# Two cross attentions: the products with the values for 512 queries at once, from operands split in two, in place of 128 queries at a time in float32

## Chip, core and metric

The kernel runs on one core of a Trainium2 chip. The metric is the device time of one execution in microseconds (us). Five engines work beside each other, each through its own list of instructions in order, and meet by semaphores: TensorE (PE, its weight loads PEld), VectorE (DVE), ScalarE (ACT), GpSimd (POOL) and SyncE (SP), which issues most transfers.

## What is computed

Two transformer layers over 1024 tokens of width 1024, float32 throughout. Each layer has a mixer, a cross attention to 256 memory tokens and a gated feed-forward part. The change touches the cross attentions alone; both have this form (the second has other weights and norms around it):

```python
def cross_attention(hn, mn, w_xq, w_xkv, w_xo):
    q = (hn @ w_xq).reshape(Bsz, S, N_XHEADS, DH_X)        # S = 1024, 4 heads of 256
    kv = mn @ w_xkv                                        # mn: 256 memory tokens
    k = kv[..., :D_MODEL].reshape(Bsz, M, N_XHEADS, DH_X)
    v = kv[..., D_MODEL:].reshape(Bsz, M, N_XHEADS, DH_X)
    s = jnp.einsum('bshd,bmhd->bhsm', q, k).astype(jnp.float32) * (DH_X ** -0.5)
    p = jax.nn.softmax(s, axis=-1).astype(v.dtype)
    o = jnp.einsum('bhsm,bmhd->bshd', p, v).reshape(Bsz, S, D_MODEL)
    return o @ w_xo
```

## The kernel before

Everything is kept transposed: features on the 128 partitions, tokens along the row. A large product is made in three passes from operands that are split into a high part (type fp32r) and the low rest: high by high, high by low, low by high. The arrays `act_hi` and `act_lo` hold the activations so split, `w_hi` and `w_lo` a block of weights; ACT makes a high part by a copy, DVE the low part by a subtraction. In the program's names `products` is the PSUM array `G` and `others` the PSUM array `N` (two times 1024 columns each), `work` is `W` (22 tiles of 128x1024), `tmp` is `TMP` (4 such tiles), and `small` holds a softmax's maxima, sums and reciprocals.

A cross attention goes through its 1024 queries in 8 chunks of 128. For a chunk c:

- ACT copies the queries of the chunk out of `W` into a buffer of `TMP` (`stage`).
- PE makes the scores of 4 heads against 256 memory tokens in float32 (`scores`, 8 products with 256 columns) into one of two slots, `N[:, 0]` or `G[:, 1]`.
- DVE takes the maxima and negates them (`largest`), ACT takes the exponentials head by head and their sums (`exps`), DVE multiplies by the reciprocals of the sums (`probs`).
- PE turns the probabilities by 8 transposes into `N[:, 1]`, ACT copies them to `TMP` (`pT`), and PE makes the products with the values in float32 (16 products with 128 columns) into `G[:, 0]`.
- ACT writes the high part of the result to `act_hi`, DVE the low part to `act_lo` (`low_part`).

The order is written out by hand. On PE a round is: transposes of c, scores of c + 2, values products of c. On DVE it is: probabilities of c + 1, maxima of c + 2, low part of c. The first two chunks' scores lie in the queries' last weight block, and beside chunks 6 and 7 PE starts on the first half of the first tile of the output weights (`half_part`: products with `w_hi` and `w_lo`, 512 columns each). The queries lie in tiles 10 to 17 of `W`, the values in 8 and 9 (first attention) or 18 and 19 (second), the keys in 20 and 21. A semaphore such as `xa_probs` counts the chunks for which a step is done; `XA0` is where the second attention's counts start.

Of the kernel before, what the change touches and what calls it, by code (L numbers as in the profile page):

```python
# [131 lines left out]
XA0 = {"1": 0, "2": NCH}  # L132
Y1_PARTS = [(0, None), (1, None), (4, 0), (5, 0), (6, 0), (7, 0), (4, 1), (5, 1), (6, 1), (7, 1), (2, None), (3, None)]
# [132 lines left out]
def program(nc, ap):  # L266
    ctx = ExitStack()
    with ctx:
# [90 lines left out]
        queries = W[:, 10:18, :]  # L359

# [38 lines left out]
        half_slot = lambda name, u: Nf[:, 0:HALF] if (name, u) == ("xo2", 0) else \  # L399
# [514 lines left out]
        def _(pe):  # L914
# [397 lines left out]
            def cross(x):  # L1312

                qs = [TMP[:, n, :].rearrange("p (k t) -> p k t", k=KT) for n in (0, 3)]
                score_slots = [Nf[:, 0:T], G[:, 1, :]]
                p_, pT = TMP[:, 1, :], TMP[:, 2, :].rearrange("p (k t) -> p k t", k=KT)

                def scores(c, slot):
                    pe.wait_ge(s("xa_q_staged"), c + 1 + XA0[x])
                    for h in range(NH):  # L1320
                        for k in range(2):
                            last = pe.matmul(score_slots[slot][:, MEM * h:MEM * (h + 1)], qs[slot][:, 2 * h + k, :],
                                             keys[:, 2 * h + k, :], start=(k == 0), stop=(k == 1))
                    last.then_inc(s("xa_scores"), 1)

                def chunk(c, slot, ahead=True, beside=None):
                    pe.wait_ge(s("xa_probs"), c + 1 + XA0[x])
                    for n in range(8):
                        last = pe.transpose(N[:, 1, n * P:(n + 1) * P], p_[:, n * P:(n + 1) * P], ident)
                    last.then_inc(s("xa_turned"), 1)  # L1330
                    if ahead:
                        scores(c + 2, slot)
                    if beside:
                        beside()
                    pe.wait_ge(s("xa_pT"), c + 1 + XA0[x])
# [5 lines left out]
                    last.then_inc(s("xa_out"), 1)  # L1341

                def chunks():

                    out, b = Nf[:, 0:HALF], BLOCK0["xo" + x]
                    pe.wait_ge(s("evacuated"), PROD0["xo" + x])
# [4 lines left out]
                    chunk(NCH - 2, 0, False, lambda: half_part(b, out, 0, (0, 1)))  # L1351
                    chunk(NCH - 1, 1, False, lambda: half_part(b, out, 0, (2, 3)))
                    return half_part(b, out, 0, (4, 5, 6, 7))

                return scores, chunks
# [427 lines left out]
            def attention(x):  # L1783
                scores, chunks = cross(x)
                attended = s("xa_o_lo"), NCH + 1 + XA0[x]

                def last_query(b, p):
# [5 lines left out]
                    scores(0, 0)  # L1793
                    half_part(b, G[:, p % 2, HALF:T], 1, range(4, 8)).then_inc(s("product_quarters"), 2)
                    scores(1, 1)

                def first_out():

                    chunks()
                    pe.wait_ge(*attended)  # L1800
                    half_part(BLOCK0["xo1"], Nf[:, HALF:T], 1, range(8)).then_inc(s("product_quarters"), 4)
# [8 lines left out]
                else:  # L1810
                    b, p = BLOCK0["q2"], PROD0["q2"]
                    for u in range(16):
                        beside = {0: lambda: half_total("pm", 1), 1: lambda: half_total("q2", 0), 9: lambda: half_total("q2", 1)}.get(u)
                        if u == 15:
                            pe.wait_ge(s("block_moved"), 32 * BLOCKED + 128)
                            scores(0, 0)
# [3 lines left out]
                    scores(1, 1)  # L1820
                    chunks().then_inc(s("product_quarters"), 4)
# [47 lines left out]
        def _(act):  # L1869
# [242 lines left out]

            def cross(x):
                qs = [TMP[:, n, :].rearrange("p (k t) -> p k t", k=KT) for n in (0, 3)]
                score_slots = [Nf[:, 0:T], G[:, 1, :]]
                pr, pT = TMP[:, 1, :], TMP[:, 2, :]
                queries_c = queries.rearrange("p k (c t) -> p k c t", t=CH)
# [4 lines left out]
                def exps(c, slot):  # L2122

                    act.wait_ge(s("xa_negmax"), c + 1 + XA0[x])
                    for h in range(NH):
                        last = act.activation(pr[:, h * MEM:(h + 1) * MEM], score_slots[slot][:, h * MEM:(h + 1) * MEM],
                                              ACT.Exp, bias=small[:, 4 + 12 * slot + h:5 + 12 * slot + h],
                                              accum_out=small[:, 8 + h:9 + h])
                    last.then_inc(s("xa_exps"), 1)

                def chunk(c, slot, ahead=3):

                    act.wait_ge(s("xa_turned"), c + 1 + XA0[x])
                    act.activation(pT, N[:, 1, :], ACT.Copy).then_inc(s("xa_pT"), 1)
                    if ahead:
                        exps(c + 1, 1 - slot)
                    if ahead == 3:
                        stage(c + 3, 1 - slot)
                    act.wait_ge(s("xa_out"), c + 1 + XA0[x])
                    apart()  # L2140
                    act.activation(hic[:, :, c, :], G[:, 0, :].rearrange("p (k t) -> p k t", k=KT), ACT.Copy)\
                       .then_inc(s("xa_o_hi"), 1)

                act.wait_ge(s("evacuated"), PROD0["q" + x] + 8)
                stage(0, 0)
                stage(1, 1)
                exps(0, 0)
                stage(2, 0)
                act.wait_ge(s("evacuated"), PROD0["xo" + x])
                with act.Fori(0, NCH // 2 - 2) as i:  # L2150
                    for n in range(2):
                        chunk(i * 2 + n, n)
                for c in range(NCH - 4, NCH):
                    chunk(c, c % 2, min(3, NCH - 1 - c))
# [173 lines left out]
            roots("q1")  # L2328
            cross("1")
# [266 lines left out]
            def in_halves(stage, post, nxt, gain, last_high, made=0):  # L2596
# [51 lines left out]
                for u in range(done + 1, last_high + 1):  # L2648
                    high(u)

# [39 lines left out]
        def _(dve):  # L2690
# [373 lines left out]

            def cross(x, last_part):
                score_slots = [Nf[:, 0:T], G[:, 1, :]]
                pr = TMP[:, 1, :].rearrange("p (h m) -> p h m", h=NH)

                def largest(c, slot):
                    dve.wait_ge(s("xa_scores"), c + 1 + XA0[x])  # L3070
                    link(dve.tensor_reduce(small[:, 20 * slot:20 * slot + 4], score_slots[slot].rearrange("p (h m) -> p h m", h=NH), AX,
                                           ALU.max))
                    dve.tensor_scalar(small[:, 4 + 12 * slot:8 + 12 * slot], small[:, 20 * slot:20 * slot + 4], -1.0, None, ALU.mult)\
                       .then_inc(s("xa_negmax"), 1)

                def probs(c):
                    dve.wait_ge(s("xa_exps"), c + 1 + XA0[x])
                    link(dve.reciprocal(small[:, 12:16], small[:, 8:12]))
                    dve.tensor_tensor(pr, pr, small[:, 12:16].rearrange("p (h m) -> p h m", m=1).to_broadcast([P, NH, MEM]),
                                      ALU.mult).then_inc(s("xa_probs"), 1)  # L3080

                def low_part(c):
                    dve.wait_ge(s("xa_o_hi"), c + 1 + XA0[x])
                    dve.tensor_tensor(loc[:, :, c, :], G[:, 0, :].rearrange("p (k t) -> p k t", k=KT), hicf[:, :, c, :],
                                      ALU.subtract).then_inc(s("xa_o_lo"), 1)

                largest(0, 0)
# [5 lines left out]
                largest(1, 1)  # L3093
                with dve.Fori(0, (NCH - 2) // 2) as i:
                    chain.enter(i, 0, 4)
                    for n in range(2):
# [3 lines left out]
                chain.leave((NCH - 2) // 2)  # L3100
                probs(NCH - 1)
                low_part(NCH - 2)
                low_part(NCH - 1)

# [365 lines left out]
            have_rstd("q1")  # L3470
            query_tiles("1")
# [345 lines left out]
            for u in range(8, 15):  # L3817
                query_half(u)
            cross("2", lambda: query_half(15))
# [124 lines left out]
```

## Time and profile before

| | us |
|---|---|
| median of 3 runs | 2755.19 (2755.03 to 2756.03) |
| profiled execution, its own time | 2756.85 |
| its span in the trace | 2754.7 |
| PE busy | 2699.7 (98%) |
| DVE, ACT, POOL busy | 1755.2, 1132.4, 1338.7 |
| mean granted clock of TensorE | 0.996 |

The median is the time that counts. The trace is of one execution, of which the span is what the instructions cover; 2.15 us of its own time lie around it. A granted clock of 1.00 is 2.4 GHz, one of 0.50 is 1.2 GHz.

### The profile page before, as it was taken

What the parts mean: (1) busy time and instruction counts of PE and PEld (TensorE: products, weight loads), DVE (VectorE), ACT (ScalarE), POOL (GpSimd) and SP (SyncE); (2) the same over time, 40 slices, a digit from 0 to 9 for tenths busy, and PEclk for the clock granted to TensorE, in tenths of its full rate; (3) what the DMA queues carried; (4) which work ended last, traced back from release to release, by engine and by line L of the source; (5) the groups of instructions that cost most, each with busy time, mean ns of one, the idle gap of its engine ahead of it and who ended that gap; (6) DMA issues with size and microseconds to landing.
All of it is one profiled execution on the core that took longest, in us unless ns stands there. A gap on an engine that the chain in (4) does not pass through costs nothing.

```text
span 2754.7 us, 36145 instructions
## 1 busy us (share of the span) xinstructions
PE 2699.7 (98%) x13022; PEld 2222.9 (81%) x13022; DVE 1755.2 (64%) x2081; ACT 1132.4 (41%) x1874; POOL 1338.7 (49%) x782
## 2 busy tenths in 40 slices
PE   8999999999999999999999999999999999999999
PEld 6888787888778888888887777778987788888886
DVE  7888643235966666976835446884448655547776
ACT  4256622232433333443413434563447333334444
POOL 4323213455689999100566331555165788884002
PEclk9999999999999999999999999999999999999999
DMA  4101324343122222641422110332022443347413
GB/s 152 41 24 34 104 85 153 122 163 112 48 91 73 87 90 73 235 171 47 151 99 92 40 38 24 130 123 91 9 93 98 157 143 123 135 152 267 165 58 138
DMA packets 109863, 291.20 MB, mean 106 GB/s; under 512 B 10032, under 2 KB 20528, under 8 KB 108976
## 3 DMA queue, kind: packets, MB, share of 16 engines
q1 hardware_dynamic: 99488, 256.74, 27.2%
q10 hardware_dynamic: 10256, 32.86, 3.2%
q8 instruction: 76, 1.25, 0.2%
q14 instruction: 43, 0.35, 0.0%
HBM read 230.32 MB, written 59.24 MB: 105 GB/s over the span
## 4 chain that ended last, share of the span: by engine, by line
PE 76%; issue 11%; DVE 6%; POOL 4%; ACT 2%; DMA 1%; ACTq 0%; POOLq 0%; DVEq 0%; SPq 0%
PE products L943 20%; PE others L1404 14%; PE products L1404 12%; PE others L1476 7%; PE products L1476 7%; POOL w_lo L758 2%; PE products L1037 1%; PE others L943 1%; PE products L1339 1%; DVE work L2760 1%; PE products L1066 1%; DMA w_raw<-wstream 1%; POOL w_hi L751 1%; PE products L1651 1%; PE others L1584 1%
## 5 line engine op out<-in xcount | busy, mean ns | idle before, releaser
L943 PE MATMUL products<-act_hi,w_hi 128*128 128x512 f32 x864 | 347.0, 402 | 1.5 <-DVE act_lo L2716 1.3
L751 POOL TENSOR_TENSOR w_hi<-w_raw,small 128x1024 fp32r<-128x1024 f32 x54 | 110.8, 2053 | 487.3 <-PE products L943 296.8
L943 PE MATMUL products<-act_hi,w_lo 128*128 128x512 f32 x864 | 337.7, 391 | 0.0
L943 PE MATMUL products<-act_lo,w_hi 128*128 128x512 f32 x864 | 337.6, 391 | 0.0
L834 POOL TENSOR_TENSOR w_lo<-w_raw,w_hi 128x512 fp32r<-128x512 f32 x200 | 307.5, 1545 | 43.8 <-ACT w_hi L2207 43.6
L943 PEld LDWEIGHTS products<-act_hi,w_hi 128*128 128x128 f32 x864 | 162.9, 189 | 42.2 <-issue 7.3
L2207 ACT ACTIVATE w_hi<-w_raw 128x512 fp32r<-128x512 f32 x240 | 146.2, 626 | 116.9 <-PE others L1404 50.6
L943 PEld LDWEIGHTS products<-act_hi,w_lo 128*128 128x128 f32 x864 | 162.7, 188 | 34.9
L943 PEld LDWEIGHTS products<-act_lo,w_hi 128*128 128x128 f32 x864 | 163.2, 189 | 31.2 <-issue 0.2
L867 POOL TENSOR_TENSOR w_lo<-w_raw,w_hi 128x512 fp32r<-128x512 f32 x8 | 10.3, 1292 | 363.7 <-ACT w_hi L2247 363.7
L758 POOL TENSOR_TENSOR w_lo<-w_raw,w_hi 128x512 fp32r<-128x512 f32 x80 | 124.4, 1575 | 117.6 <-ACT w_hi L2559 117.6
L1037 PE MATMUL products<-act_hi,w_hi 128*128 128x512 f32 x408 | 166.3, 408 | 8.1 <-POOL w_lo L758 4.3
L1037 PE MATMUL products<-act_lo,w_hi 128*128 128x512 f32 x408 | 159.7, 392 | 0.0
L1037 PE MATMUL products<-act_hi,w_lo 128*128 128x512 f32 x408 | 159.5, 391 | 0.0
L763 POOL TENSOR_TENSOR w_lo<-w_raw,w_hi 128x1024 fp32r<-128x1024 f32 x54 | 148.6, 2751 | 4.2
L1404 PE MATMUL others<-act_hi,w_hi 128*128 128x512 f32 x336 | 131.1, 390 | 0.5 <-ACT work L2221 0.5
L1404 PE MATMUL others<-act_lo,w_hi 128*128 128x512 f32 x336 | 130.9, 389 | 0.0
L1404 PE MATMUL products<-act_hi,w_hi 128*128 128x512 f32 x304 | 118.3, 389 | 0.0
L1404 PE MATMUL products<-act_lo,w_hi 128*128 128x512 f32 x304 | 118.3, 389 | 0.0
L886 POOL TENSOR_TENSOR w_hi<-w_raw,small 128x1024 fp32r<-128x1024 f32 x22 | 46.9, 2133 | 120.5 <-PE products L943 104.6
L1037 PEld LDWEIGHTS products<-act_hi,w_hi 128*128 128x128 f32 x408 | 76.9, 188 | 32.6 <-POOL w_lo L758 7.2
L1404 PE MATMUL others<-diff_hi,w_hi 128*128 128x512 f32 x248 | 98.0, 395 | 3.2 <-DVE diff_lo L3142 3.2
(617 smaller groups left out, 7318.8 us busy)
## 6 DMA issues: line engine op xcount, KB each, us to landing
w_raw<-wstream SPq DMA_DIRECT2D x155, 512.0 KB, 3.5
w_raw<-wstream SPq DMA_DIRECT2D x168, 256.0 KB, 2.6
work<-wstream SPq DMA_DIRECT2D x52, 512.0 KB, 4.4
parked_sums<-work SPq DMA_DIRECT2D x20, 1024.0 KB, 4.8
parked_hidden<-work SPq DMA_DIRECT2D x40, 512.0 KB, 3.0
raw<-parked_sums SPq DMA_DIRECT2D x28, 512.0 KB, 7.8
raw<-parked_hidden SPq DMA_DIRECT2D x20, 512.0 KB, 7.0
work<-parked_hidden SPq DMA_DIRECT2D x20, 512.0 KB, 8.1
```

Source lines behind the costliest of these rows:

```text
L751: pool.tensor_tensor(w_hi[:, slot, :], w_raw[:, slot, :], zeros, ALU.add)\
L758: last = pool.tensor_tensor(w_lo[:, slot, c], w_raw[:, slot, c], w_hi[:, slot, c].bitcast(F32), ALU.subtract)
L763: pool.tensor_tensor(w_lo[:, slot, :], w_raw[:, slot, :], w_hi[:, slot, :].bitcast(F32), ALU.subtract).then_inc(s("weights_split"), 1)
L834: pool.tensor_tensor(ring_lo[slot], part_source[(n - 1) % 7], ring_hi[slot].bitcast(F32), ALU.subtract)\
L886: pool.tensor_tensor(high, w_raw[:, b % 2, :], zeros, ALU.add).then_inc(s("weights_high"), 1)
L943: last = pe.matmul(out[:, c], a[:, ws, w], x[:, k, c], start=(k == 0 and i == 0), stop=(k == KT - 1 and i == 2))
L1037: last = pe.matmul(out, a[:, b % 2, w], x[:, k, c], start=(k == 0 and i == 0), stop=(k == KT - 1 and i == 2))
L1066: last = pe.matmul(z1_slots[j][:, c], a[:, j, w], x[:, k, c], start=(k == 0 and i == 0), stop=(k == KT - 1 and i == 2))
L1339: last = pe.matmul(G[:, 0, k * P:(k + 1) * P], values_of[x][:, m, k * P:(k + 1) * P], pT[:, 2 * (k // 2) + m, :], start=(m == 0), stop=(m ...
L1404: last = pe.matmul(out, a[slot][:, w], x(k), start=(start and k == 0 and i == 0), stop=(k == 3 and i == 2), skip_group_check=not start)
L1476: last = pe.matmul(step_bank(g, o), a[slot][:, w], v[x], start=(fresh and m == 0), stop=(i == ROUND - 1 and m == 2), skip_group_check=True)
L2207: act.activation(ring_hi[RING[i]], part_source[i], ACT.Copy).then_inc(s("parts_high"), 1)
```

## The change

The products with the values are made for half of the queries (512) and one head at a time: 12 products with 512 columns, three passes over fp32r operands. For that the values are split ahead of the attention (`values_high` on ACT, `values_low` on DVE), and so are the turned probabilities of each chunk: ACT writes their high part over the chunk's queries in `W` (`turned_high`), DVE their low part into the second half of `act_lo` (chunks 0 to 3) or `act_hi` (4 to 7) (`turned_low`). Scores read the queries where they lie. The transposes of a chunk now wait for the low part of the chunk before, since all chunks are turned into the same `N[:, 1]`. The result of half a head is split by `out_high` and `out_low`, and the first output tile's products follow head by head (`out`).

```diff
 def cross(x):                                          # TensorE
-    def scores(c, slot):
-        pe.wait_ge(s("xa_q_staged"), c + 1 + XA0[x])
+    def scores(c):
+        pe.wait_ge(s("evacuated"), PROD0["q" + x] + (8 if c < 4 else 9 if x == "1" else 16))
+        if c >= 2:
+            pe.wait_ge(s("xa_exps"), XA0[x] + c - 1)
...
-    def chunk(c, slot, ahead=True, beside=None):
-        pe.wait_ge(s("xa_probs"), c + 1 + XA0[x])
-        for n in range(8):
-            last = pe.transpose(N[:, 1, n * P:(n + 1) * P], p_[:, n * P:(n + 1) * P], ident)
-        last.then_inc(s("xa_turned"), 1)
-        if ahead:
-            scores(c + 2, slot)
-        if beside:
-            beside()
-        pe.wait_ge(s("xa_pT"), c + 1 + XA0[x])
-        pe.wait_ge(s("xa_o_lo"), c + 1 + XA0[x])
-        for k in range(KT):
-            for m in range(2):
-                last = pe.matmul(G[:, 0, k * P:(k + 1) * P], values_of[x][:, m, k * P:(k + 1) * P],
-                                 pT[:, 2 * (k // 2) + m, :], start=(m == 0), stop=(m == 1))
+    def turn(c):
+        pe.wait_ge(s("xa_probs"), XA0[x] + c + 1)
+        if c:
+            pe.wait_ge(s("xa_split_lo"), XS0[x] + c)
+        for n in range(KT):
+            last = pe.transpose(turned_at[:, n * P:(n + 1) * P], prob_of(c)[:, n * P:(n + 1) * P], ident)
+        last.then_inc(s("xa_turned"), 1)
+    def values(half, h):
+        pe.wait_ge(s("xa_split_lo"), XS0[x] + 4 * half + 4)
+        if half == 0:
+            pe.wait_ge(s("xa_o_lo"), XA0[x] + 1 + h)
+        elif h != 1:
+            pe.wait_ge(s("xa_o_lo"), XA0[x] + 1 + 4 + max(h - 1, 0))
+        high, low = turned_hi[:, :, half_of(half)], (act_hi if half else act_lo)[:, :, half_of(1)]
+        for e in range(2):
+            k = 2 * h + e
+            for m in range(2):
+                for i, (a, v) in enumerate(((values_hi, high), (values_hi, low), (values_lo[x], high))):
+                    last = pe.matmul(attended_at(half, h)[:, half_of(e)], a[:, m, k * P:(k + 1) * P], v[:, 2 * h + m, :],
+                                     start=(m == 0 and i == 0), stop=(m == 1 and i == 2))
+        last.then_inc(s("xa_out"), 1)
...
     def chunks():
-        with pe.Fori(0, (NCH - 2) // 2) as i:
-            for n in range(2):
-                chunk(i * 2 + n, n)
...
+        turn(0)
+        scores(2)
+        turn(1)
+        scores(3)
+        turn(2)
+        scores(4)
+        turn(3)
+        scores(5)
+        turn(4)
+        scores(6)
+        values(0, 0)
+        turn(5)
+        scores(7)
+        values(0, 1)
+        pe.wait_ge(s("weights_split"), b + 1)
+        pe.wait_ge(s("xa_exps"), XA0[x] + 7)
+        out(0, 0)
+        values(0, 2)
+        turn(6)
+        out(0, 1)
+        values(0, 3)
+        turn(7)
+        out(0, 2)
+        last = out(0, 3)
...
+        for h in range(NH):
+            values(1, h)

 def cross(x, last_part):                               # VectorE
...
-        for n in range(2):
-            probs(i * 2 + (n + 1))
-            largest(i * 2 + (n + 2), n)
-            low_part(i * 2 + n)
...
+    largest(1)
+    largest(2)
+    probs(1)
+    for c in range(4):
+        turned_low(c)
+        largest(c + 3)
+        if c < 3:
+            probs(c + 2)
+    probs(5)
+    out_low(0, 0)
+    turned_low(4)
+    largest(7)
+    probs(6)
+    out_low(0, 1)
+    turned_low(5)
+    probs(7)
...
 def cross(x):                                          # ScalarE
-    def stage(c, slot):
-        act.activation(qs[slot], queries_c[:, :, c, :], ACT.Copy).then_inc(s("xa_q_staged"), 1)
...
+    exps(0)
+    exps(1)
+    for c in range(4):
+        turned_high(c)
+        exps(c + 2)
+    out_high(0, 0)
+    turned_high(4)
+    exps(6)
...
```

How this moves instructions, in the first attention; the second has the same rows. On PE, from the transposes of chunk 0, before: `L1329` are the transposes, `L1322` the scores, `L1339` the products with the values.

```order
L1329 MATMUL others<-cst,tmp 128x128 [waits xa_probs]
L1329 MATMUL others<-cst,tmp 128x128 x7
L1319 REGISTER_ALU
L1322 MATMUL others<-work,tmp 128x256 [waits xa_q_staged]
L1322 MATMUL others<-work,tmp 128x256 x7
L1339 MATMUL products<-tmp,work 128x128 [waits xa_o_lo,xa_pT]
L1339 MATMUL products<-tmp,work 128x128 x15
L1327 REGISTER_ALU
L1329 MATMUL others<-cst,tmp 128x128 [waits xa_probs]
```

The same place of the changed kernel, where `L1344` are the transposes and `L1334` the scores:

```order
L1344 MATMUL others<-cst,tmp 128x128 [waits xa_probs]
L1344 MATMUL others<-cst,tmp 128x128 x7
L1334 MATMUL others<-work 128x256 [waits xa_exps,evacuated]
L1334 MATMUL others<-work 128x256 x7
L1344 MATMUL others<-cst,tmp 128x128 [waits xa_split_lo,xa_probs]
```

The 16 products with the values between two chunks' transposes are gone, and the later transposes wait for `xa_split_lo` too. On DVE, before, a round starts at the reciprocals of chunk c + 1 (`L3078`), with the multiplication, the maxima of c + 2 (`L3071`), their negation and the low part of c (`L3084`) behind it.

```order
L3078 RECIPROCAL small<-small 128x4 [waits xa_exps]
L255 ISA
L3079 TENSOR_TENSOR tmp<-tmp,small 128x1024 [waits dve_chain]
L3070 REGISTER_ALU
L3071 TENSOR_REDUCE small<-others 128x4 [waits xa_scores]
L255 REGISTER_ALU
L3073 TENSOR_SCALAR small<-small 128x4 [waits dve_chain]
L3083 REGISTER_ALU
L3084 ISA [waits xa_o_hi]
L3084 TENSOR_TENSOR act_lo<-products,act_hi 128x8x128
```

In the changed kernel, from the maxima of chunk 3 to those of chunk 4 (`L3138` maxima, `L3144` and `L3146` probabilities of chunk 2, `L3153` the low part of the turned chunk 1):

```order
L3138 TENSOR_REDUCE small<-products 128x4 [waits xa_scores]
L3139 TENSOR_SCALAR small<-small 128x4 [waits dve_chain]
L3144 RECIPROCAL small<-small 128x4 [waits xa_exps]
L3146 TENSOR_TENSOR tmp<-tmp,small 128x1024 [waits dve_chain]
L3153 TENSOR_TENSOR act_lo<-others,turned_hi 128x8x128 [waits xa_split_hi]
L3138 TENSOR_REDUCE small<-others 128x4 [waits xa_scores]
```

The maxima of the later chunk have moved ahead of the probabilities of the earlier one, and the low part of a turned chunk, which is new, stands behind both.

On PE, behind the scores of chunk 6, the first products with the values (`L1359`) now stand between two chunks' transposes (the other ten of the twelve left out):

```order
L1334 MATMUL others<-work 128x256 x7
L1359 MATMUL products<-turned_hi,values_hi 128x512 [waits xa_o_lo,xa_split_lo]
L1359 MATMUL products<-act_lo,values_hi 128x512
...
L1344 MATMUL others<-cst,tmp 128x128 [waits xa_split_lo,xa_probs]
```

They wait for the low part of chunk 3 and write where 128 queries' products were written before.

## Rows read from the trace of the kernel before

**Rows 1.** The page's chain that ended last, shares of the span by engine.

```profile
PE 76%; issue 11%; DVE 6%; POOL 4%; ACT 2%; DMA 1%; ACTq 0%; POOLq 0%; DVEq 0%; SPq 0%
```

**Rows 2.** Windows, both attentions from chunk 0's transposes: engine busy times, then granted clock.

```profile
531.32:599.60 68.28, 67.74 (x466) 62.68 (x466) 30.00 (x36) 35.50 (x79) 30.98 (x21) 1.00 0.39 147
1924.34:1987.28 62.94, 62.28 (x441) 58.18 (x440) 28.84 (x36) 33.09 (x77) 1.12 (x1) 1.00 0.03 9
```

**Rows 3.** Timeline of PE, one chunk: start, duration, engine, line; idle time in brackets.

```profile
562.91 1.04 PE L1329 MATMUL others<-cst,tmp 128*128 128x128 f32 x8
563.79 3.62 PE L1322 MATMUL others<-work,tmp 128*128 128x256 f32 x16
567.24 3.73 PE L1339 MATMUL products<-tmp,work 128*128 128x128 f32 x32
570.82 1.04 PE L1329 MATMUL others<-cst,tmp 128*128 128x128 f32 x8
```

**Rows 4.** Timeline of PE where the first output tile ends and the second begins.

```profile
599.37 0.39 PE L960 MATMUL others<-act_hi,w_lo 128*128 128x512 f32 x1
599.60 0.39 PE L943 MATMUL products<-act_hi,w_hi 128*128 128x512 f32 x1
```

**Rows 5.** Timeline of DVE, probabilities and maxima one behind the other.

```profile
543.31 0.18 DVE L3078 RECIPROCAL small<-small 128x4 f32<-128x4 f32 x1 [1.38 <-ACT tmp L2126]
543.52 1.22 DVE L3079 TENSOR_TENSOR tmp<-tmp,small 128x1024 f32<-128x1024 f32 x1
544.66 1.22 DVE L3071 TENSOR_REDUCE small<-products 128x4 f32<-128x1024 f32 x1
545.91 0.17 DVE L3073 TENSOR_SCALAR small<-small 128x4 f32<-128x4 f32 x1
```

**Rows 6.** Timeline: scores to maxima; high part, low part and an exponential of one chunk.

```profile
521.68 3.61 PE L1322 MATMUL others<-work,tmp 128*128 128x256 f32 x16
525.33 1.23 DVE L3071 TENSOR_REDUCE small<-others 128x4 f32<-128x1024 f32 x1 [5.48 <-PE others L1322]
...
539.52 1.02 ACT L2141 ACTIVATE act_hi<-products 128x1024 f32 x1 [3.21 <-PE products L1339]
...
540.70 1.23 DVE L3084 TENSOR_TENSOR act_lo<-products,act_hi 128x1024 f32 x1 [2.46 <-ACT act_hi L2141]
...
541.34 0.48 ACT L2126 ACTIVATE tmp<-others,small 128x256 f32<-128x256 f32 x1
```

**Rows 7.** Timeline: idle time of ACT and DVE ahead of the attentions; the memory's load.

```profile
519.88 2.01 ACT L2120 ACTIVATE tmp<-work 128x1024 f32<-128x1024 f32 x2 [75.19 <-DVE work L3047]
1912.25 0.69 DVE L3792 SCALAR_TENSOR_TENSOR work<-products,rstd 128x512 f32<-128x512 f32 x1 [4.75 <-PE products L1037]
591.60 0.34 ACTq L1906 DMA_DIRECT2D work<-memT  x1
597.29 1.92 ACT L2104 ACTIVATE work<-work 128x2048 f32<-128x2048 f32 x1 [4.68 <-DMA work<-memT]
```

**Rows 8.** Timeline of PE: the four longest idle times after 150 us, elsewhere in the program.

```profile
1711.64 1.08 PE L1722 MATMUL products<-hi_free,lo_free 128*128 128x64 f32 x8 [2.52 <-DVE lo_free L3670]
1777.19 0.50 PE L1037 MATMUL products<-act_hi,w_hi 128*128 128x512 f32 x1 [2.33 <-POOL w_lo L758]
2133.99 0.76 PE L1404 MATMUL products<-diff_hi,w_hi 128*128 128x512 f32 x1 [2.73 <-DVE diff_lo L3131]
2144.77 0.79 PE L1404 MATMUL others<-diff_hi,w_hi 128*128 128x512 f32 x1 [3.22 <-DVE diff_lo L3142]
```

**Rows 9.** Windows right behind the last three of these; granted clock is third from the end.

```profile
1778.61:1782.03 3.42, 3.42 (x10) 2.65 (x9) 2.16 (x3) 3.15 (x4) 2.59 (x2) 0.50 0.34 134
2133.60:2137.01 3.41, 3.02 (x7) 2.47 (x8) 3.41 (x6) 2.62 (x4) 2.14 (x2) 0.50 0.21 67
2143.84:2147.25 3.41, 2.48 (x6) 2.00 (x7) 3.41 (x4) 0.00 (x0) 2.01 (x2) 0.50 0.20 68
2147.25:2150.67 3.42, 3.42 (x10) 2.64 (x9) 3.23 (x4) 0.32 (x1) 0.00 (x0) 0.50 0.14 56
```

More of the change, by code:

```diff
@@ L1357, in first_up_in_halves @@
+                    turn(7)
+                    out(0, 2)
+                    last = out(0, 3)
+                    if x == "2":
+                        last.then_inc(s("product_quarters"), 4)
+                    for h in range(NH):
+                        values(1, h)
+                return scores, chunks, out
             def first_up_in_halves():
@@ L1783, in attention @@
             def attention(x):
-                scores, chunks = cross(x)
+                scores, chunks, out = cross(x)
                 attended = s("xa_o_lo"), NCH + 1 + XA0[x]
@@ L1792, in last_query @@
                     half_part(b, G[:, p % 2, HALF:T], 1, range(4))
-                    scores(0, 0)
+                    scores(0)
                     half_part(b, G[:, p % 2, HALF:T], 1, range(4, 8)).then_inc(s("product_quarters"), 2)
-                    scores(1, 1)
+                    scores(1)
                 def first_out():
                     chunks()
-                    pe.wait_ge(*attended)
-                    half_part(BLOCK0["xo1"], Nf[:, HALF:T], 1, range(8)).then_inc(s("product_quarters"), 4)
+                    for h in range(NH):
+                        last = out(1, h)
+                    last.then_inc(s("product_quarters"), 4)
                 if x == "1":
@@ L1819, in attention @@
                     pe.wait_ge(s("evacuated"), p + 14)
-                    scores(1, 1)
-                    chunks().then_inc(s("product_quarters"), 4)
+                    scores(1)
+                    chunks()
                     b, p = BLOCK0["xo2"], PROD0["xo2"]
@@ L2144, in cross, with turned_high @@
[L2144 to L2150, printed above, removed]
-                    for n in range(2):
-                        chunk(i * 2 + n, n)
-                for c in range(NCH - 4, NCH):
-                    chunk(c, c % 2, min(3, NCH - 1 - c))
+                def turned_high(c):
+                    act.wait_ge(s("xa_turned"), XA0[x] + c + 1)
+                    act.activation(turned_hi_c[:, :, c, :], turned_at.rearrange("p (k t) -> p k t", k=KT), ACT.Copy)\
+                       .then_inc(s("xa_split_hi"), 1)
@@ new lines, in out_high @@
+                def out_high(half, h):
+                    act.wait_ge(s("xa_out"), XA0[x] + 4 * half + h + 1)
+                    act.activation(act_hi[:, 2 * h:2 * h + 2, half_of(half)], halves(attended_at(half, h)), ACT.Copy)\
+                       .then_inc(s("xa_o_hi"), 1)
+                exps(0)
[5 more added lines that the diff above has]
+                turned_high(4)
@@ L2156, in differences_scaled @@
+                exps(6)
+                out_high(0, 1)
+                turned_high(5)
+                exps(7)
+                out_high(0, 2)
+                turned_high(6)
+                out_high(0, 3)
+                turned_high(7)
+                for h in range(NH):
+                    out_high(1, h)
             def differences_scaled(name):
@@ L2328, in _ @@
             roots("q1")
+            for n in range(2):
+                values_high("1", n)
             cross("1")
@@ L3085, in low_part, with out_low @@
+                def out_low(half, h):
+                    dve.wait_ge(s("xa_o_hi"), XA0[x] + 4 * half + h + 1)
+                    k = slice(2 * h, 2 * h + 2)
+                    dve.tensor_tensor(act_lo[:, k, half_of(half)], halves(attended_at(half, h)), hi_as_f32[:, k, half_of(half)],
                                       ALU.subtract).then_inc(s("xa_o_lo"), 1)
-                largest(0, 0)
+                largest(0)
                 if x == "1":
@@ L3092, in cross @@
                     last_part()
[L3093 to L3096, printed above, removed]
-                        probs(i * 2 + (n + 1))
-                        largest(i * 2 + (n + 2), n)
-                        low_part(i * 2 + n)
[L3100 to L3103, printed above, removed]
+                largest(1)
[14 more added lines that the diff above has]
+                probs(7)
+                out_low(0, 2)
+                turned_low(6)
+                out_low(0, 3)
+                turned_low(7)
+                for h in range(NH):
+                    out_low(1, h)
             def ffn(name, conv_tiles):
```

102 lines of the change are left out of this document (57 added, 45 removed).

## The prediction

> **What bounds the kernel now.** I read the page's chain of waits first: 76% of it is TensorE (PE) [rows 1]. Then the two stages that change, as windows: PE is busy 67.7 of 68.28 us in the first attention and 62.3 of 62.94 us in the second, at full clock, while DVE and ACT work less than 36 us in either [rows 2]. What shortens PE's list gains there, and a wait on PE costs its whole length, since nothing behind it has slack on PE. Last I read one chunk in order of time: the transposes start at 562.91, the scores 0.88 us later, the values products 3.45 us after that, and 3.58 us later the next transposes [rows 3]. That is a round of 7.91 us without idle time on PE. The reader should see why: while the values products run, DVE and ACT get the next probabilities ready.
>
> **Part by part: PE's work.** The values products leave: 8 chunks of 3.58 us, 28.6 us an attention. In their place come 2 halves of 4 heads of 12 products, 96, each with 512 columns from fp32r operands. The trace has none that read these arrays, but products of the same shape and type start 0.23 us apart [rows 4]; their own duration of 0.39 us bounds the price above, and below it 0.23 has no reason to fall. At 0.23 they cost 22.1 us, so 6.5 us of PE work an attention are saved; at 0.39 they would cost 37.4 us, 15.4 more. I take 0.23. Scores, transposes and output products stay as many as they were.
>
> **What is hidden.** The queries' staging copies on ACT leave; ACT has idle time before every chunk, as the 3.21 us ahead of the high part [rows 6], so that is worth nothing. The values' split adds two copies and two subtractions of 128x1024, at 1.02 and 1.23 us [rows 6]. Ahead of the first attention ACT idles 75 us, and DVE has 4.75 us between two query tiles in the second [rows 7]; without that cover they would cost at most 4.5 us an attention. The turned probabilities' high part takes the place of the copy `pT` on ACT. The first attention's last product releases ACT's load of the second memory; it landed and was squared 7.6 us after its issue [rows 7], and PE wants it one whole weight block behind the output's second half, 48 products or 11 us at 0.23 and 5.5 us more. It stays hidden. SP's weight loads and POOL's splits wait for PE's blocks and only get more time.
>
> **Where the new wait is.** Between the transposes of c and of c + 1 PE now has only the scores of c + 2. The later transposes wait for the probabilities of c + 1 and for the low part of turned chunk c. DVE's list puts both behind the maxima of c + 2, which need just those scores. So nothing of the three runs beside PE. One round, step by step: transposes 0.88; scores to their end 3.62 [rows 3]; to DVE 0.04, from 521.68 + 3.61 to 525.33 [rows 6]; maxima 1.25, negation 0.17, reciprocals to multiplication 0.21, multiplication to the next instruction 1.14 [rows 5]; low part 1.23; back to PE 0.16, taken as from ACT to DVE (539.52 + 1.02 to 540.70) [rows 6]. That makes 8.70 us, in which PE stands idle 4.20. ACT is not on this path: four exponentials of at most 0.48 and the high part of 1.02 [rows 6] fit beside the scores and the maxima.
>
> **The sum at full clock, one attention.** From the transposes of chunk 0 to those of 4, four rounds: 34.8 us. From 4 to 5 the first values products, 2.76 us, lie behind the scores, but the transposes of 5 now also wait behind `out_low` and the low part of 4, and ACT's high part of 4 stands behind `out_high`: 4.33 for transposes and scores (562.91 to 567.24), 2.76, a tail of 0.16 (0.39 less 0.23), then 0.16 + 1.02 + 0.16 + 1.14 + 1.23 + 0.16, which makes 11.1, with 3.9 idle. From the transposes of 5: 4.33, seven values groups of 2.76, two more transposes of 0.88 and eight output groups of 1.38 are 36.5. Each values group's result passes ACT and DVE before PE goes on with it, 0.16 + 0.16 + 1.02 + 0.16 + 1.23 + 0.16 = 2.89 us; where PE has only 1.38, 2.26 or 2.76 us of other work meanwhile, it idles 1.5, twice 0.63 and twice 0.13. That is 39.5. Together 85.4 against 68.28 us now, 17.1 more. In the second attention the last four output groups (5.5 us) lie outside the stretch: 79.9 against 62.94, 17.0 more. Full clock thus gives 34 us more in all.
>
> **The clock.** Five idle times of 3.9 to 4.2 us in each attention are longer than any in the trace since its start. Of its four longest, 2.33, 2.73 and 3.22 us [rows 8] are each followed by a granted clock of 0.50 for 3.42, 3.41 and 6.83 us (1.2 instead of 2.4 GHz) [rows 9]; the one of 2.52 us is not. In those spells PE was busy 3.42, 3.02 and 5.90 us, of which half is lost: 1.7, 1.5 and 2.95 us. I charge 2.5 us for each of the ten idle times, nearer to the longest since all ten are longer. Bounds are 1.5, the cheapest spell, and 4.33, a whole burst of transposes and scores at half clock. That adds 25 us (15 to 43). The Trainium skill's page "TensorE: Matmul & The Clock Gate" (section on HAM oscillation) has a rule that speaks against this change: bursts of matmuls with waits between them fall back to the low clock each time, so every burst starts cold. By that rule the time is that of my forecast; without it, that of the first rival, and the trace agrees with it in three of four cases.
>
> Sum: 34 + 25 = 59 us on the profiled execution's 2756.85 (its span of 2754.7 and 2.15 around it). The median of the runs shown is 1.66 lower, so 2755.19 + 59 = **2814**.
>
> **Rivals.**
> 1. The same waits at full clock throughout: 2755.2 + 34 = 2789. For it speaks the 2.52 us that cost no clock, against it that these idle times are 4 us, ten times.
> 2. The half-rate spells run into each other, until the second half's values products: five bursts of 4.33, four values groups, four output groups and two transposes take twice their time, 40 us more an attention, 2869. The trace's spells ended while PE worked on [rows 9], which speaks against it.
> 3. The other side: DVE's steps fit under the scores, as probabilities and low part do now, and PE never idles at these five places. An attention then takes 85.4 less 20.7, 64.7 us, 3.6 less than now: 2748. It decides once the chain behind the scores is shorter than 0.7 us on average; the maxima and their negation alone are 1.42 [rows 5], and they can't start before the scores end.
> 4. The change does not do what it says on PE and its waits shrink to what it saves, no difference: 2755. It would need the idle times at a sixth of their size.
>
> **Chances.** Forecast 0.70, rival 1 0.17, rival 2 0.05, rival 3 0.04, rival 4 0.04. About 0.2%, 5.5 us, is what a measurement of this kernel can tell from no change. Rival 3 alone is faster, rival 4 the same, the rest slower: 0.04, 0.04, 0.92. The range reaches from rival 1 to the forecast with spells of 4.33 us: 2788 to 2832, leaving out 0.13. The forecast's own is 2804 to 2832, by the spells' bounds.
>
> **What the changed profile would show.** Five idle times of about 4 us before the transposes of chunks 1 to 5 in each attention, released by DVE's low part of the turned chunk; rounds of 8.7 us or more; the stretch up to the second output tile at 85 us without and some 98 us with the clock's part; windows of granted clock 0.50 inside both attentions; values products 0.23 us apart at full clock. I am wrong if PE waits there for less than 1 us, if those products start much further apart than 0.23 us, or if the clock stays at 1.00.

## The result

The changed kernel takes 2808.55 us (median of 5 runs, 2804.57 to 2809.23) against 2755.03 for the kernel before on the same chip. The ratio is 1.019, with a 95% interval of 1.0178 to 1.0203: 53.5 us slower. The forecast was 2814 with a range of 2788 to 2832.

The chain that ended last is still one of TensorE [rows 1], with little new in it; the page's first part gives PE 96% busy and the chain's line reads:

```profile
PE 74%; issue 12%; DVE 6%; POOL 5%; ACT 2%; DMA 1%; ACTq 0%; POOLq 0%; DVEq 0%; SPq 0%
```

So the page hides the loss, and the stages have to be looked at by themselves. The windows of the changed kernel come as in [rows 2]: the stretch, its length, the busy times of PE, of PE's weight loads, of DVE, ACT and POOL, and third from the end the granted clock. The first two rows run from chunk 0's transposes to the second output tile, as [rows 2] do; the next two begin at the first scores, a start that suits every kernel below; the last is all that lies between the attentions.

```profile
529.54:624.45 94.91, 70.42 (x305) 58.23 (x305) 43.47 (x44) 29.53 (x73) 28.87 (x21) 0.89 0.35 128
1949.84:2035.49 85.65, 64.28 (x281) 52.46 (x280) 36.62 (x43) 28.12 (x71) 5.42 (x3) 0.90 0.04 13
519.91:624.45 104.54, 80.05 (x349) 66.48 (x348) 47.91 (x49) 31.46 (x81) 31.93 (x22) 0.90 0.32 116
1937.49:2035.49 98.00, 76.63 (x337) 62.98 (x336) 40.80 (x49) 30.05 (x79) 12.80 (x6) 0.91 0.06 21
624.45:1937.49 1313.04, 1295.03 (x6238) 1058.71 (x6237) 874.26 (x983) 519.19 (x842) 707.06 (x396) 1.00 0.28 95
```

The same stretches of the kernel before, from the first scores:

```profile
521.68:599.60 77.92, 77.38 (x510) 70.94 (x509) 34.44 (x41) 38.58 (x89) 34.05 (x22) 1.00 0.34 128
1911.98:1987.28 75.30, 74.64 (x497) 68.71 (x496) 33.02 (x42) 35.97 (x86) 8.50 (x4) 1.00 0.06 20
```

The first attention has become 26.62 us longer and the second 22.70, 49.3 together. The spans of the two profiled executions, 2802.8 and 2754.7, differ by 48.1, so the other stretches give nothing that counts. PE now stands idle 24.49 us in the first attention (104.54 less 80.05) and 21.37 in the second, where it was 0.54 and 0.66. And although it has less to do, it is busy longer, at a granted clock of 0.90 and 0.91.

Both show in PE's timeline, of which these are the first attention's chunks (start, duration, engine, line; in brackets the idle time before, and who ended it):

```profile
529.54 1.04 PE L1344 MATMUL others<-cst,tmp 128*128 128x128 f32 x8
530.42 3.62 PE L1334 MATMUL others<-work 128*128 128x256 f32 x16
538.99 1.94 PE L1344 MATMUL others<-cst,tmp 128*128 128x128 f32 x8 [4.95 <-DVE act_lo L3153]
540.72 4.88 PE L1334 MATMUL products<-work 128*128 128x256 f32 x16
550.76 1.94 PE L1344 MATMUL others<-cst,tmp 128*128 128x128 f32 x8 [5.15 <-DVE act_lo L3153]
...
560.70 1.94 PE L1344 MATMUL others<-cst,tmp 128*128 128x128 f32 x8 [4.08 <-DVE act_lo L3153]
562.43 4.28 PE L1334 MATMUL products<-work 128*128 128x256 f32 x16
570.79 1.94 PE L1344 MATMUL others<-cst,tmp 128*128 128x128 f32 x8 [4.08 <-DVE act_lo L3153]
...
576.94 0.40 PE L1359 MATMUL products<-act_lo,values_hi 128*128 128x512 f32 x1
577.17 0.39 PE L1359 MATMUL products<-turned_hi,values_lo 128*128 128x512 f32 x1
...
584.28 1.94 PE L1344 MATMUL others<-cst,tmp 128*128 128x128 f32 x8 [4.67 <-DVE act_hi L3153]
```

The values products that held transposes and next transposes apart in [rows 3] are gone, and in their place stand waits of 4 to 5 us that DVE's line 3153, the low part of the turned chunk, ends. Behind each of them the eight transposes take 1.94 us instead of 1.04: the clock has fallen. Three windows laid on such spells, stretches at a granted clock of 0.50:

```profile
536.45:543.28 6.83, 4.29 (x14) 3.79 (x15) 2.39 (x2) 2.04 (x7) 0.17 (x1) 0.50 0.61 207
570.58:573.99 3.41, 3.20 (x12) 2.96 (x13) 0.06 (x1) 0.00 (x0) 0.00 (x0) 0.50 0.58 203
584.23:587.64 3.41, 3.36 (x12) 3.11 (x13) 0.00 (x0) 0.00 (x0) 0.00 (x0) 0.50 0.48 154
```

In the second attention the five waits are 4.09, 4.08, 4.09, 4.08 and 3.60 us, and all but the last have such a spell behind them.

### The profile page after: what moved, and what is told of

It is laid out like the page before. It is cut to its first block, busy times and chain, and to the rows that moved or that the text cites. A ratio compares the mean times of both kernels' runs of the same rounds, so it can differ in the third digit from the quotient of the medians.

```text
span 2802.8 us, 35390 instructions
## 1 busy us (share of the span) xinstructions
PE 2704.4 (96%) x12702; PEld 2211.7 (79%) x12702; DVE 1781.5 (64%) x2101; ACT 1122.7 (40%) x1862; POOL 1337.0 (48%) x782
## 3 DMA queue, kind: packets, MB, share of 16 engines
q8 instruction: 77, 1.26, 0.2%
## 4 chain that ended last, share of the span: by engine, by line
PE 74%; issue 12%; DVE 6%; POOL 5%; ACT 2%; DMA 1%; ACTq 0%; POOLq 0%; DVEq 0%; SPq 0%
PE products L953 20%; PE others L1448 14%; PE products L1448 12%; PE others L1520 7%; PE products L1520 7%; POOL w_lo L768 2%; PE products L1047 1%; PE others L953 1%; DVE work L2820 1%; POOL w_hi L761 1%; PE products L1076 1%; PE products L1695 1%; DMA w_raw<-wstream 1%; PE others L1628 1%; PE products L1359 1%
## 5 line engine op out<-in xcount | busy, mean ns | idle before, releaser
L773 POOL TENSOR_TENSOR w_lo<-w_raw,w_hi 128x1024 fp32r<-128x1024 f32 x54 | 148.5, 2751 | 4.2
```

The lines of the kernel that those rows point to most:

```text
L773: pool.tensor_tensor(w_lo[:, slot, :], w_raw[:, slot, :], w_hi[:, slot, :].bitcast(F32), ALU.subtract).then_inc(s("weights_split"), 1)
```

## Experiments

The theory at this point: the loss is (a) PE's wait for DVE's chain behind the scores, because nothing else of PE's list stands between two sets of transposes, and (b) the half clock that follows the waits; the work itself has become shorter. The rivals: the new products or hidden edits cost the time, the low clock costs next to nothing beside the waits, or DVE is simply too slow for the new split, in whatever order.

**The scores one chunk earlier on PE.** Only the order of PE's list is changed; no operation leaves or is added.

```diff
-                    turn(0)
                     scores(2)
-                    turn(1)
+                    turn(0)
                     scores(3)
-                    turn(2)
+                    turn(1)
...
                     scores(6)
+                    turn(4)
                     values(0, 0)
-                    turn(5)
                     scores(7)
+                    turn(5)
```

> The changed kernel with one exchange on TensorE alone: the scores of chunk c + 3 come ahead of the transposes of c + 1, so three chunks' scores are made before the first transposes (and those of chunk 7 ahead of the transposes of 5). Order theory (PE waits because the maxima that VectorE's list puts ahead of the probabilities need scores that were issued just before): the maxima are ready early, a round falls from 8.7 to some 4.4 us, no idle time over 1 us before the transposes of chunks 1 to 4, clock 1.00 in both attentions, some 66 and 60 us from the first transposes to the second output tile, time 2750 (2746 to 2757). Form theory (the split of the turned probabilities into one PSUM buffer and the three passes cost the time, whatever the order): high part, low part and hand-overs still stand between two chunks' transposes, time above 2785. In between, if VectorE's 4.1 us of work a round sets the pace: 2757 to 2770.

Measured: 2751.01 us (2747.67 to 2754.8, 11 runs) against 2756.69 for the kernel before on that chip, a ratio of 0.998 (0.9971 to 0.9989). All 53 us are gone, and the rest of the change is worth 5.7 us. One part of the expectation was missed: in the first attention two waits over 1 us, 1.48 and 1.45, are left ahead of transposes. Its windows from the first scores to the second output tile:

```profile
523.66:599.76 76.10, 71.58 (x350) 59.65 (x348) 47.36 (x49) 31.39 (x81) 31.71 (x22) 1.00 0.37 135
1914.86:1984.90 70.04, 68.46 (x338) 57.44 (x337) 40.79 (x49) 29.73 (x79) 12.80 (x6) 1.00 0.09 29
```

These rows also give the price of the clock in the changed kernel, since PE executes the same instructions in both: 80.05 less 71.58 is 8.5 us in the first attention, 76.63 less 68.46 is 8.2 in the second. And against the kernel before they give what the new products save at full clock: 77.38 less 71.58 is 5.8, 74.64 less 68.46 is 6.2. The rivals of the costly products, of the hidden edits and of the slow DVE are out: all of these instructions are in this run too, and in the second attention PE hardly waits for DVE, a round taking 4.33 us:

```profile
1930.67 1.04 PE L1344 MATMUL others<-cst,tmp 128*128 128x128 f32 x8
1931.54 3.62 PE L1334 MATMUL products<-work 128*128 128x256 f32 x16
1935.00 1.04 PE L1344 MATMUL others<-cst,tmp 128*128 128x128 f32 x8
```

**The maxima last on DVE.** The changed kernel with PE's list as it is; in each round DVE makes the probabilities of c + 1 and the low part of chunk c ahead of the maxima of c + 2.

```diff
-                largest(2)
-                probs(1)
                 for c in range(4):
+                    probs(c + 1)
                     turned_low(c)
-                    largest(c + 3)
-                    if c < 3:
-                        probs(c + 2)
+                    largest(c + 2)
                 probs(5)
+                largest(6)
```

> The changed kernel with one exchange on VectorE alone: in the four rounds probabilities of c + 1 and the low part of turned chunk c come ahead of the maxima of c + 2; TensorE's order stays. Order theory: ScalarE's exponentials (1.9 us) then stand between maxima and probabilities, so idle time before the transposes of 1 to 4 falls from 4.1 to some 1.7 us and does not vanish; too short for the clock to fall; the wait before the transposes of 5 stays. Time 2776 (2768 to 2786). Form theory: no change, 2804 to 2812.

Measured: 2773.29 us (2770.67 to 2776.66), ratio 1.0057 (1.0042 to 1.0073). So which of DVE's steps stand behind the scores decides the wait's length. Three chunks of the first attention:

```profile
539.85 1.06 PE L1344 MATMUL others<-cst,tmp 128*128 128x128 f32 x8 [2.37 <-DVE act_lo L3153]
540.75 5.31 PE L1334 MATMUL products<-work 128*128 128x256 f32 x16
545.89 1.04 PE L1344 MATMUL others<-cst,tmp 128*128 128x128 f32 x8
...
552.24 1.07 PE L1344 MATMUL others<-cst,tmp 128*128 128x128 f32 x8 [1.85 <-DVE act_lo L3153]
```

What is left is one wait of 2.37 us, others of 1.4 to 1.9, and one of 3.59 in each attention, between the transposes of 4 and 5, which this edit leaves alone. The clock falls three times in the attentions, behind both waits of 3.59 and behind the one of 2.37, where the scores take 5.31 us instead of 3.62. That last one the expectation did not have: it had the shortened waits at some 1.7 us and no spell behind them.

**Work in the gap.** The changed kernel with six more float32 products of 256 columns after each of the scores of 2 to 5. Nobody reads what they write; nothing else is changed, so this version does more work than the changed kernel.

```diff
+                def filler():
+                    pe.wait_ge(s("evacuated"), PROD0["q" + x] + (9 if x == "1" else 16))
+                    for _ in range(6):
+                        pe.matmul(G[:, 0, 0:MEM], keys[:, 0, 0:P], keys[:, 0, :], start=True, stop=True)
...
                     scores(2)
+                    filler()
                     turn(1)
```

> The changed kernel with work added and nothing taken away: behind the scores of chunks 2 to 5 TensorE makes six more float32 products (256 columns, 2.7 us) from the keys into the free half of PSUM, which nobody reads. They end before the transposes could start. Clock theory (the idle times also cost clock): granted clock 1.00 in the first four rounds, faster than the changed kernel by 8 spells of 1 to 2 us: 2795 (2790 to 2800), with idle times of 1.4 us where 4.1 were. If the clock costs nothing because the low spells fall into the waits: 2804 to 2812, no gain.

Measured: 2797.89 us (2795.61 to 2799.93), ratio 1.0151 (1.0135 to 1.0166). It is 10.7 us faster than the changed kernel for doing more, with intervals that don't overlap (1.0166 lies below 1.0178). The second attention shows how:

```profile
1947.93 1.04 PE L1344 MATMUL others<-cst,tmp 128*128 128x128 f32 x8
1948.80 3.62 PE L1334 MATMUL others<-work 128*128 128x256 f32 x16
1952.26 2.75 PE L1372 MATMUL products<-work 128*128 128x256 f32 x12
1956.51 1.06 PE L1344 MATMUL others<-cst,tmp 128*128 128x128 f32 x8 [1.49 <-DVE act_lo L3163]
1957.40 3.62 PE L1334 MATMUL products<-work 128*128 128x256 f32 x16
...
1965.11 1.06 PE L1344 MATMUL others<-cst,tmp 128*128 128x128 f32 x8 [1.50 <-DVE act_lo L3163]
```

From transposes to transposes the first round takes 8.58 us here and in the changed kernel alike, where it stands at full clock too; the second takes 8.60 here and 10.95 in the changed kernel, at half clock for a part:

```profile
1949.84 1.04 PE L1344 MATMUL others<-cst,tmp 128*128 128x128 f32 x8
...
1958.42 1.94 PE L1344 MATMUL others<-cst,tmp 128*128 128x128 f32 x8 [4.09 <-DVE act_lo L3153]
1960.15 5.14 PE L1334 MATMUL products<-work 128*128 128x256 f32 x16
1969.37 1.32 PE L1344 MATMUL others<-cst,tmp 128*128 128x128 f32 x8 [4.08 <-DVE act_lo L3153]
```

The chain on DVE is the same, so the waits' part of the loss stays, and the clock's part goes, but for one spell in each attention behind the wait ahead of chunk 5, which has no filler. That the low clock costs next to nothing is refuted.

**The queries' staging alone.** The kernel before, with scores straight from the queries instead of from ACT's staged copies, and nothing else of the change (PE's loop over the chunks is written out for it).

```diff
-                    pe.wait_ge(s("xa_q_staged"), c + 1 + XA0[x])
...
-                            last = pe.matmul(score_slots[slot][:, MEM * h:MEM * (h + 1)], qs[slot][:, 2 * h + k, :],
+                            last = pe.matmul(score_slots[slot][:, MEM * h:MEM * (h + 1)], queries[:, 2 * h + k, c * CH:(c + 1) * CH],
```

> The kernel before with one part of the change alone: no staged queries, scores read them where they lie (TensorE's chunk loop written out, since a slice in a loop would move). If the staging copies are hidden, as the prediction has it: no difference, 2750 to 2760, and attention stretches of 68.3 and 62.9 us. Rival: ScalarE's copies held the exponentials back, then 3 to 10 us faster.

Measured: 2755.33 us (2753.19 to 2761.61) against 2756.69, ratio 0.9998 (0.9989 to 1.0007). In the trace the stretches from chunk 0's transposes to the second output tile take 68.27 and 62.94 us, for 68.28 and 62.94 in [rows 2]. The copies were hidden, as the prediction had it.

**A better version.** In the scores-first order's trace two more waits stand in each attention's second part, 1.11 and 0.2 us: a values group waits until the group before it has been drained from the same PSUM banks. Here the group (0, 2) gets the other score slot, freed a little earlier by the order of ACT and DVE.

```diff
-        attended_at = lambda half, h: G[:, h % 2 if half else 0, :]
+        attended_at = lambda half, h: G[:, h % 2 if half else int(h == 2), :]
...
-                        pe.wait_ge(s("xa_o_lo"), XA0[x] + 1 + h)
+                        pe.wait_ge(s("xa_o_lo"), XA0[x] + 1 + (0, 1, 1, 2)[h])
+                        if h == 2:
+                            pe.wait_ge(s("xa_exps"), XA0[x] + 8)
...
-                out_high(0, 1)
                 turned_high(5)
                 exps(7)
+                out_high(0, 1)
...
-                out_low(0, 1)
                 turned_low(5)
+                out_low(0, 1)
```

> The scores-first order, with the third values group of the first half (0,2) put into the banks of the odd score slot, so that it need not wait until group (0,1) has been drained; to free that slot in time ACT makes the last exponentials before the high part of group (0,1), and DVE the low part of turned chunk 5 before that of group (0,1). Theory (a wait on PE costs its whole length here, as PE has no slack): the waits of 1.11 and 0.2 us in each attention go, 2.6 us in all, so 2748.5 us (2747 to 2750) against 2751 for the scores-first order. Rival (these waits are made up elsewhere, or the drains become late for the output products): no gain, 2750 to 2752.

Measured: 2743.93 us (2742.76 to 2746.34) against 2755.12, ratio 0.9958 (0.9945 to 0.9972). This is faster than both kernels of the case, and below the range that was expected (2747 to 2750), so the theory had the size wrong. The attentions now take

```profile
522.29:596.55 74.26, 71.06 (x350) 59.76 (x348) 47.00 (x49) 31.43 (x81) 31.23 (x22) 1.00 0.37 135
1908.68:1976.86 68.18, 67.91 (x337) 57.58 (x336) 40.72 (x49) 29.75 (x79) 12.79 (x6) 1.00 0.09 30
```

1.84 and 1.86 us less than in the scores-first order, more than the 1.3 of the two waits. The spans of the two traced executions, 2751.2 and 2742.3, differ by 8.9 us, so 5.2 lie outside the attentions, where this edit changes nothing. There PE is busy at a granted clock of 0.50 for 33.8 us in the scores-first order's execution and for 23.3 in this one; half of the 10.5 us between them is 5.3. So about 3.7 us are shown to be the edit's, and the rest goes with spells in stretches that both versions share.

**The last two waits.** In both of these versions two waits of 1.48 and 1.45 us are left in the first attention. Beside the first, in the scores-first order, stand these rows of DVE and POOL:

```profile
539.16 2.28 DVE L3146 TENSOR_TENSOR tmp<-tmp,small 128x1024 f32<-128x1024 f32 x1
544.02 1.23 DVE L3146 TENSOR_TENSOR tmp<-tmp,small 128x1024 f32<-128x1024 f32 x1
...
539.10 1.26 POOL L828 TENSOR_TENSOR work<-work 128x512 f32<-128x512 f32 x1
```

The multiplication of the probabilities takes 2.28 us beside POOL's work and 1.23 without it. The last run moves it ahead of the maxima, in the first attention alone.

```diff
+                    if x == "1":
+                        probs(c + 1)
+                        turned_low(c)
+                        largest(c + 2)
+                    else:
                         turned_low(c)
                         largest(c + 3)
                         if c < 3:
                             probs(c + 2)
```

> The kernel of the third slot, with DVE's list in the first attention as in the run of the maxima last (probabilities of c + 1, low part of turned chunk c, maxima of c + 2). In the scores-first order's trace two waits of PE are left before transposes of the first attention, 1.48 and 1.45 us, in the two rounds in which POOL works beside DVE and DVE's multiplication of the probabilities takes 2.3 instead of 1.23 us. Theory (these two waits come from the stretched multiplication, which stands behind the maxima and before the low part): started before the maxima it ends some 1.4 us earlier, the two waits go, 2 to 3 us, so 2746 us (2744.5 to 2748). Rival (the later maxima and exponentials make the next transposes late instead): 2749 to 2753, with new waits of some 1 us in the other rounds.

Measured: 2747.38 us (2744.8 to 2749.37) against 2755.12, ratio 0.9969 (0.9957 to 0.9981): it lies in the theory's range only because the version before it had come out lower than expected. Against that version it is 3.4 us slower at the median, with single runs that overlap, and its first attention is longer in the trace, 76.72 us from 521.45 to 598.17 for 74.26. So the gain did not come, and the rival's wait did. The waits ahead of the transposes are gone, and PE waits ahead of the scores instead:

```profile
541.34 3.69 PE L1334 MATMUL others<-work 128*128 128x256 f32 x16 [1.44 <-ACT tmp L2180]
547.25 3.69 PE L1334 MATMUL products<-work 128*128 128x256 f32 x16 [1.34 <-ACT tmp L2180]
554.11 3.69 PE L1334 MATMUL others<-work 128*128 128x256 f32 x16 [2.29 <-ACT tmp L2180]
```

Line 2180 are the exponentials: they wait for the maxima, which are now DVE's last step, and only when they are through is their score slot free. 5.07 us of waits have taken the place of 2.93.

## Why the prediction was right, and where a size was off

**The wait (right).** The prediction had five waits of 4.20, 4.20, 4.20, 4.20 and 3.9 us in each attention, released by DVE's low part. Measured: 4.95, 5.15, 4.08, 4.08 and 4.67, then 4.09, 4.08, 4.09, 4.08 and 3.60, all released as it said. The round at full clock is 8.58 us for 8.70 predicted. The first two and the 4.67 are longer by about what DVE's multiplication takes more, 2.09, 2.16 and 2.28 us instead of the 1.22 of [rows 5], beside POOL's work on the streamed block. The prediction took its duration from a row without that neighbour, though the same trace also has 2.18 us, at 528.97, and 1.69, at 567.22. The smaller waits in the second part come to 1.6 and 1.4 us (3.0 predicted). Altogether PE's added idle time is 23.95 and 20.71 us, 44.7, where the prediction's terms make 47: 34 us more at full clock and 13 saved.

**PE's saving (right, a little high).** 6.5 us an attention were predicted, 5.8 and 6.2 measured by the scores-first order. The products start 0.23 us apart at full clock, as the pitch of [rows 4]; the bound of 0.39 did not come.

**What was said to be hidden (right).** The staging alone is worth nothing, and the stretch between the attentions, with the second memory's load in it, takes 1313.04 us for 1312.38 before; its neighbours keep their lengths, as the difference of the spans shows.

**The clock (the step that was mis-sized).** The term "ten idle times × 2.5 us" made 25; measured are 8.5 and 8.2, 16.6 us. Nine of the ten waits had a spell behind them, so one cost 1.85 us on average, just above the lower of the bounds given (1.5, 15 us in all). The choice of a value near the longest, "since all ten are longer", was the error: a longer wait didn't make a longer spell. Seven of nine lasted 3.41 us, the one at the longest wait of 5.15 among them, and two 6.83, at 4.95 and 4.09, and part of a spell falls into the wait itself, as the window at 536.45 shows: 6.83 us long, PE busy 4.29. What a spell costs is about half of PE's busy time in it: PE is busy 31.7 us in the nine, and half of that is 15.9, for the 16.6 measured. The Trainium skill's page "TensorE: Matmul & The Clock Gate" (section on HAM oscillation) has each burst behind a long wait start cold; here six of ten did (1.94 us for the transposes), and three more, in the second attention, fell to half clock 0.6 to 0.7 us after their transposes had begun (1.32, 1.38 and 1.42 us).

The sum by what was measured: 44.7 of idle time, less 12.0 saved, plus 16.6 of clock, 49.3 for the two attentions (the windows' 26.62 and 22.70). That profiled execution is the fastest of its five runs, 4.0 us below their median; where the others lose those is not in any trace. By the traced spans the forecast's 59 us stand against 48.1, by the medians against 53.5. That 2814 lies so near to the median is thus in part luck: the 5.4 us between the two losses are no term of the prediction's sum.

**The rivals.** The first (full clock throughout, 2789) fell with the windows of 0.50 and with the filler. The second (half clock throughout, 2869) fell as its counter-argument said: the spells end while PE works on, and the clock is 0.90 on average. The third (no waits, 2748) needed DVE's chain behind the scores to be shorter than 0.7 us; as the kernel is written it isn't, but with the scores one chunk earlier the same change gives 2751, and 2744 with the third slot. Its price for the change without those waits was thus about right. The fourth (no difference) would have needed the waits at a sixth of their size.

## What to carry to other kernels

Work that only one engine can do between two of its own steps is also the cover for the chain that runs through the other engines; before shortening or moving it, add up that chain from the last thing it needs to the thing that is waited for. Here an order one step deeper, with the same instructions, turned 53 us lost into a gain. Where the clock falls at a wait on TensorE, count half of the busy time in the spell, not a price that grows with the wait.

## What was not expected of the hardware

An idle time's length alone doesn't settle whether the clock falls. The wait of 2.52 us ahead of line 1722 [rows 8] left the clock at 1.00 in the kernel before; at the same place in the scores-first order a wait of 2.52 us has a spell of 6.83 us behind it, as this window of that run shows.

```profile
1711.95:1718.78 6.83, 6.83 (x27) 5.80 (x28) 3.90 (x11) 3.17 (x5) 0.00 (x0) 0.50 0.02 5
```

In all eight traces of this case that wait is 2.52 or 2.53 us long; the products right behind it take 1.08 us in four of them and 1.75 to 1.94 in the other four, though no version differs in that part of the program.

Waits of 2.37 us in the first attention have a spell in the run with the maxima last, as shown above, and none in the filler's. The last of the five waits of the second attention, 3.60 us, has none in the changed kernel and has one in the filler's. These are the filler's 2.37, the changed kernel's 3.60 and the filler's 3.60, each with the transposes behind it:

```profile
543.07 1.07 PE L1344 MATMUL others<-cst,tmp 128*128 128x128 f32 x8 [2.37 <-DVE act_lo L3163]
...
2002.51 1.07 PE L1344 MATMUL others<-cst,tmp 128*128 128x128 f32 x8 [3.60 <-DVE act_hi L3153]
...
1993.20 1.94 PE L1344 MATMUL others<-cst,tmp 128*128 128x128 f32 x8 [3.60 <-DVE act_hi L3163]
```

Operations of DVE and POOL that run side by side take longer in some pairs and not in others. In the changed kernel DVE's multiplication of the probabilities (both operands in SBUF) and POOL's line 826 stretch together, and DVE's subtraction that reads PSUM keeps its time right beside POOL:

```profile
547.31 2.16 DVE L3146 TENSOR_TENSOR tmp<-tmp,small 128x1024 f32<-128x1024 f32 x1
549.40 1.21 DVE L3153 TENSOR_TENSOR act_lo<-others,turned_hi 128x1024 fp32r<-128x1024 f32 x1
...
548.35 2.25 POOL L826 TENSOR_TENSOR work<-work 128x512 f32<-128x512 f32 x1
```

The Trainium skill's page "SBUF — State Buffer" (section "SBUF: two separate sides") says that a DVE operation with two SBUF inputs and a GpSimd operation that reads SBUF exclude each other for a whole instruction; these rows agree, 2.16 against 1.22 us in [rows 5] and 2.25 against 1.26 for line 826 elsewhere. In the first attention the five multiplications that run beside POOL's work take 2.09 to 2.28 us and the other three 1.23; in the second, where POOL does nothing beside them, all eight take 1.22 or 1.23. No run here takes POOL's work away from the first attention, so that it causes the stretching is argued from the rows, not shown.
